# Eighty-odd more products without use in TensorE's waits, in a kernel of eight transformer stages

**Profile.** How to read it: one execution, slowest core, us unless ns; L and a number is a source line. 1 busy time by engine, 2 the same in 40 slices (tenths; PEclk the granted TensorE clock), 3 DMA queues, 4 the chain that set the end, 5 groups by cost and what they waited for, 6 DMA issues and landing times. The chain is left out here.

```text
span 2354.3 us, 29279 instructions
## 1 busy us (share of the span) xinstructions
PE 2210.3 (94%) x11084; PEld 1804.7 (77%) x11084; DVE 1819.5 (77%) x2179; ACT 1489.7 (63%) x1879; POOL 34.7 (1%) x53
## 2 busy tenths in 40 slices
PE   8889999899899997998999798999999999999996
PEld 6767888696678886866887567888888888888885
DVE  2578999655889997756553667888898888989897
ACT  3438888532488885533443454777787777877774
POOL 0000000000000000000000000000000000000000
PEclk9979999899799999999999898999999999999999
DMA  8269999544599986515661208998998989989892
GB/s 289 76 243 354 357 354 349 186 131 151 213 364 349 352 319 187 157 37 197 220 216 67 58 1 329 333 393 324 336 380 322 394 324 346 370 328 388 323 360 90
DMA packets 315296, 621.87 MB, mean 264 GB/s; under 512 B 13436, under 2 KB 108380, under 8 KB 315152
## 3 DMA queue, kind: packets, MB, share of 16 engines
q1 hardware_dynamic: 310848, 608.43, 72.3%
q0 software_dynamic: 3872, 11.28, 1.6%
q10 hardware_dynamic: 432, 0.23, 0.1%
HBM read 618.84 MB, written 1.06 MB: 263 GB/s over the span
## 5 line engine op out<-in xcount | busy, mean ns | idle before, releaser
L952 DVE TENSOR_TENSOR block_lo<-gu_raw,block_hi 128x1024 fp32r<-128x1024 f32 x396 | 468.7, 1221 | 56.6 <-ACT block_hi L864 49.7
L864 ACT CAST block_hi<-gu_raw 128x1024 fp32r<-128x1024 f32 x396 | 410.1, 1051 | 73.0 <-PE ps L759 39.1
L759 PE MATMUL ps<-block_hi,xe_hi 128*128 128x512 f32 x792 | 314.2, 397 | 0.6 <-DVE xe_lo L977 0.6
L759 PE MATMUL ps<-block_hi,xe_lo 128*128 128x512 f32 x792 | 309.7, 391 | 0.0
L759 PE MATMUL ps<-block_lo,xe_hi 128*128 128x512 f32 x792 | 309.2, 390 | 0.0
L1341 DVE TENSOR_TENSOR block_lo<-gu_raw,block_hi 128x1024 fp32r<-128x1024 f32 x256 | 298.6, 1219 | 9.2 <-ACT block_hi L1229 7.5
L952 DVE TENSOR_TENSOR block_lo<-dn_raw,block_hi 128x1024 fp32r<-128x1024 f32 x198 | 235.3, 1223 | 38.9 <-ACT block_hi L864 35.2
L1229 ACT CAST block_hi<-gu_raw 128x1024 fp32r<-128x1024 f32 x256 | 252.3, 1049 | 10.6 <-PE ps L1090 9.5
L864 ACT CAST block_hi<-dn_raw 128x1024 fp32r<-128x1024 f32 x198 | 203.8, 1049 | 39.3 <-PE ps L759 36.5
L1090 PE MATMUL ps<-block_hi,pair_x 128*128 128x512 f32 x512 | 205.5, 401 | 0.0
L1090 PE MATMUL ps<-block_lo,pair_x 128*128 128x512 f32 x512 | 202.2, 395 | 0.0
(11 more groups left out here) (447 smaller groups left out, 3956.3 us busy)
## 6 DMA issues: line engine op xcount, KB each, us to landing
gu_raw<-moe_w_gate SPq DMA_DIRECT2D x99, 1024.0 KB, 8.4
gu_raw<-moe_w_up SPq DMA_DIRECT2D x99, 1024.0 KB, 8.4
dn_raw<-moe_w_down SPq DMA_DIRECT2D x99, 1024.0 KB, 9.2
gu_raw<-w_gate SPq DMA_DIRECT2D x64, 1024.0 KB, 7.5
gu_raw<-w_up SPq DMA_DIRECT2D x64, 1024.0 KB, 7.5
dn_raw<-w_down SPq DMA_DIRECT2D x64, 1024.0 KB, 7.5
gu_raw<-even_w_in SPq DMA_DIRECT2D x12, 1024.0 KB, 11.0
gu_raw<-ffn_w_gate SPq DMA_DIRECT2D x11, 1024.0 KB, 5.5
```

The lines of the kernel that those rows point to most:

```text
L759: mm = pe.matmul(PS[:, part, :], (B.xehi, B.xelo)[pa][e % 2][:, k, :], (B.whi, B.wlo)[pw][:, b, (k % 2) * 512:(k % 2 + 1) * 512], start=(k ...
L864: nc.scalar.copy(B.whi[:, wide_buffer(ph, block), :], src).then_inc(s.dn_hi if block[2] == 2 else s.gu_hi, 1)
L952: nc.vector.tensor_tensor(B.wlo[:, b, :], wide_raw(ph, *block)[0], B.whi[:, b, :].bitcast(F32), SUB).then_inc(s.dn_lo if block[2] == 2 els ...
```

**Timings so far.**

| what | before |
|---|---|
| median of 3 runs | 2359.99 us (2358.86 to 2360.7) |
| profiled execution, its own time | 2356.7 us, span 2354.3 us |
| mean granted clock of TensorE | 0.963 of full |
| TensorE busy, weight loads | 2210.3 us (94%), 1804.7 us (77%) |
| VectorE, ScalarE, GpSimd busy | 1819.5 (77%), 1489.7 (63%), 34.7 us (1%) |
| DMA | 621.87 MB, mean 264 GB/s |

**Computes.**

```python
def first_block(x, mem, ...):            # twice
    z = x @ w_in                         # 1024 -> 1536, then 2048
    tok = spatial_gating(gelu(z...)) or short_conv_mixer(z...)
    xa = memory_cross_attention(q, mem, w_kv[i])
    x = layer_norm(ALPHA * x + concat([tok, xa]) @ w_out[i])
    f = grouped_moe(x, ...)              # router, 16 experts of width 512, top 2 in one of 4 groups
    x = layer_norm(ALPHA * x + f)

def second_block(x, ...):
    # layer 0: gated linear attention and differential attention, 4 heads each
    x = _layer_norm(ALPHA * x + _even_mixer(x, ...))
    x = _layer_norm(ALPHA * x + _swiglu(x, w_gate, w_up, w_down))        # width 2816
    # layer 1: latent attention, 16 heads
    x = _layer_norm(ALPHA * x + _mla_mixer(x, ...))
    x = _layer_norm(ALPHA * x + _moe_swiglu(x, router_w, ...))           # 8 experts of width 2816, top 2
```

**Modification.** At the places below, TensorE gets further products of the identity with a constant, 512 columns wide. They are issued ahead of a wait, or right behind one, and their results are used by nobody. Three new waits tell when the bank they write is free (`pickT_out` at an expert's turn, `probT` and `all_taken` in mixers). All other work, its order and its data stay.

```diff
 # pe_idle_work(pe, bank, count); end of F's last unit
         pe_turn(pe, ph, last)
+        pe_idle_work(pe, 3, 2)
         pe_down(pe, ph, last)
 # pe_pair_turn, packed experts
         pe.wait_ge(s.gut_out, 2 * (x0 + e) + 2)
+        if e == 1:
+            pe.wait_ge(s.pickT_out, 2 * (ph.experts // 2 * ph.r + 2))
+        if e in (1, ph.experts - 1):
+            pe_idle_work(pe, 1, 2)
 # pe_packed_phase
         pe_pair_pickT(pe, ph, 3)
+        pe_idle_work(pe, 7, 4)
         pe.wait_ge(s.xe_lo, 2 * j0 + 2)
...
+        pe_idle_work(pe, 1, 2)
         pe_pair_scatter(pe, ph, E - 1)
 # pe_router, all three expert stages
+        pe_idle_work(pe, 7, 2)
         pe.wait_ge(s.xT_ready, ph.n_xT)
...
         mm.then_inc(sem("logits"), 1)
-        pe_idle_work(pe, 7, 1)
+        pe_idle_work(pe, 7, 6 if isinstance(ph, Packed) else 3)
         pe.wait_ge(sem("chosen"), ph.r + 1)
...
         pe.matmul(PS[:, ph.lg_bank + 1, 2 * E:3 * E], ones, M[:, 1, :], ...).then_inc(sem("counted"), 1)
+        pe_idle_work(pe, 7, 1)
 # pe_before_turn, after each stage
-        if not isinstance(ph, Mixer):
-            pe_idle_work(pe, 0, 5)
+        if isinstance(ph, Packed):
+            pe_idle_work(pe, 0, 8)
+        elif not isinstance(ph, Mixer):
+            pe_idle_work(pe, 0, 7)
         else:
-            pe_idle_work(pe, 0 if ph.kind == "even" else piece_bank(ph, len(ph.pieces)), 3)
+            pe_idle_work(pe, 0 if ph.kind == "even" else piece_bank(ph, len(ph.pieces)), 5)
 # pe_piece(..., idle=0), behind its waits for the bank
+        pe_idle_work(pe, b, idle)
 # out_product: M0, M1, M3
+            pe_idle_work(pe_, 4, 2)
             for n in range(2):
                 pe_piece(pe_, ph, k0 + n, cat_halves, turned=False, all_read=(n == 0))
 # M1, piece 1
-                pe_piece(pe_, ph, 1, (x_hi, x_lo), turned=True)
+                pe_piece(pe_, ph, 1, (x_hi, x_lo), turned=True, idle=3)
 # M0
+                all_taken(pe_, ph, 2)
+                pe_idle_work(pe_, 2, 2)
                 all_taken(pe_, ph, out_at)
...
                 mm.then_inc(sem("mixed"), 1)
+                pe_idle_work(pe_, 2, 2)
                 pe_.wait_ge(sem("tok"), 1)
 # M2
             pe_.wait_ge(sem("probT"), b0 + h + 1)
+            if h == 3:
+                pe_idle_work(pe_, 6, 2)
...
-            pe_piece(pe_, ph, 4, x, turned=False)
+            pe_piece(pe_, ph, 4, x, turned=False, idle=4)
...
             pe_att(pe_, 0)
+            pe_.wait_ge(sem("probT"), b0 + 2)
+            pe_idle_work(pe_, 6, 2)
             pe_gla_scores(pe_, 0)
 # M3
             pe_first_piece(pe_, ph, (x_hi, x_lo), turned=False, all_read=True)
+            pe_idle_work(pe_, 2, 4)
             all_taken(pe_, ph, 1)
```

More of the change, by code:

```diff
@@ L1983, in weights, with pe_piece @@
         return B.gu[ph.slots[k]][:].rearrange("p k c -> p (k c)")[:, 0:kd * cols].rearrange("p (k c) -> p k c", k=kd)
-    def pe_piece(pe, ph, k, xt, turned, all_read=False):
+    def pe_piece(pe, ph, k, xt, turned, all_read=False, idle=0):
         p = ph.p0 + k
```

**Predicted.** TensorE, busy 94% of the span, loses some 87 us to its clock. Packed routers 10, third about 5, episodes 13, less overruns about 8 and loads perhaps 2: minus 18 us, so 2,342 us, range 2,328 to 2,358.

**Outcome.** Faster: a run takes 0.84% less time than it did.

| what | before | after |
|---|---|---|
| median of 4 runs | 2359.43 us (2355.85 to 2360.7) | 2339.72 us (2332.77 to 2340.89) |
| ratio, with its 95% interval | | 0.9916 [0.9901, 0.993] |
| span of the profiled execution | 2354.3 us | 2338.6 us |
| mean granted clock | 0.963 | 0.986 |

The account below looks back on a forecast made before the run.

Parts of the forecast that it names:

- the mechanism: At TensorE's waits, some 84 products without use, about 72 us, go into about 144 us idle and keep the clock full.
- the routers': Three routers: gathers, counts, logits and first expert's products at full clock; two packed routers give 10 us, the third about 5.
- the shorter episodes: Some eleven low-clock episodes of 3 to 9 us, like that at 444, give 1 to 2 us each, together 13.
- The third router: The router besides the two packed ones was to give back about 5 us.
- Six products behind the logits: First router's gap of 5.6 us: six products fit in 5.2 at full clock; at half they need 10.3.
- The two products ahead of the turn and the two ahead of the logits: In the first router, they close waits of about 2 us each, so the full clock was expected behind them.
- The strongest counter-case: Clock falls anyway; router fills overrun by 4.6 us, 70 other products by a quarter microsecond each; near 2,375 us; slower: 0.12.
- Overruns: Fills longer than their waits take back about 8 us of the gain.
- the forecast had 0.9: One product without use takes about 0.9 us of TensorE at full clock, about 1.7 at half.

**Why the prediction was right in its sum and wrong in where the gain lies.**

The forecast was 2,342 us, a gain of 18 us; measured were 2339.7 us and 19.8 us (0.9916 of before, 0.9901 to 0.993). The direction and the mechanism hold: the granted clock rose from 0.963 to 0.986, the 84 products went mostly into idle time, and what TensorE does behind a filled wait runs at 2.4 GHz instead of 1.2. Two terms of the sum were off in opposite directions, the routers' (too large) and that of the shorter episodes (too small), so that the sum came within 2 us of the measured gain is in part luck.

**The main cause.** The gain comes from places where everything waits for TensorE: the turns and scatters at the second and the last experts (an expert's turn is the 16 small products that turn its gate and up results), the ends of the feed-forward stages and the turns of x behind them. With only the 22 fills there the kernel took 0.994 of before [0.9918, 0.9963], 14.2 us of the 19.8. In the first packed stage the step from the second expert's turn to the third's fell from 21.4 to 18.4 us and the end of the stage, from the last expert's turn to the turn of x, from 24.81 to 20.85, since the clock no longer falls at their waits of 2.4 to 2.7 us (in the second packed stage that end took 20.5 us before as well); the turns of x behind the packed stages fell from 3.67 to 1.97 us. The first and the fourth mixer add 3.8 and 2.8 to 4.3 us. The forecast had 13 us for "some eleven shorter episodes" at 1 to 2 us each. That term was too small: the ends alone gave more, and single episodes gave 3 to 4 us where the clock had fallen.

**The step that failed: what the routers give back.** The forecast took the gathers at half clock (8 in 1.91 us), halved them, and came to 15 us for three routers, VectorE keeping 2 us in each packed one. The gathers did halve, to 1.05 us. But from the turn of x to the first expert's product the first router fell only from 29.60 to 28.96 us and the second rose from 29.97 to 30.23; up to the point where the first expert's gate and up results are turned both had taken 46.54 us and took 46.43 and 46.65. VectorE works there without a break from the choice of experts to the low halves of the first pair, and 6 us of that are the overflow lists (the tokens beyond an expert's capacity), behind which the low halves stand. They were ready at about 155.2 us, 7 us after the gathers. So VectorE kept nearly all of the gain, not 2 of 7 us. Taking the lists out showed it: it shortened that part of each packed stage by 2.8 us in the kernel before and by 5.7 and 5.9 us in the changed one, and the whole kernel by 6.1 and 11.3 us. The third router, put at 5 us, gave 0.3: from the turn of x to the first expert's product it took 23.37 us instead of 23.69. With only the 37 router fills the kernel took 0.9973 of before [0.9961, 0.9985], 6.4 us instead of 15, and the profiled execution with them shows none of it in the packed routers (46.69 and 46.64 us). The busy count of VectorE before, 17.84 of 20 us, had hinted at it: a chain that is nearly always busy leaves its neighbour little to shorten.

**Fills that nearly fit.** Six products behind the logits were put at 5.2 us, if the clock was full. They took 6.6 (135.21 to 141.85 us), as the clock was at 0.58 of full from 134 to 138 us, and ended about 0.6 us later than VectorE's choice (about 141.2). The two products ahead of the turn and the two ahead of the logits were to keep the clock full there; they did not quite. The strongest counter-case, each such fill at half rate throughout and 4.6 us late, did not come.

**Fills that don't.** Overruns were put at 8 us spread over the rest. Two fills alone make up most of it: the three products in the second mixer's piece 1 and the four in the third's piece 4 stand where TensorE did not wait at all, and cost 2.1 and 3.0 us in the trace. Without them the kernel took 0.9881 of before [0.9859, 0.9903], 28.1 us faster instead of 19.8. That is 0.7 to 0.8 us for each product in the trace, where the forecast had 0.9. The forecast had roughly the price and not the place; the group of 25 fills inside the mixers, taken alone, makes the kernel 4.7 us slower (1.002 [1.0007, 1.0034]), though in the first and the fourth mixer they save 3.8 and 2.8 to 4.3 us.

**Where the other two thirds of the clock went.** The mean granted clock gave back 54 us of full-rate time, and the profiled span shows 16. The two packed routers were at half clock for about 27 us each before and are for about 10 now, as windows of 2 us show, which is 8.5 us of full-rate time each, and up to the turn of the first expert's results they returned 0.1 and -0.1 us. That is the largest piece found, 17 us; the two fills that stand in no wait are the second, 5 us. The remaining 16 us were not followed place by place. The wide stage's router changed little: its stretch at half clock went from some 20 to some 14 us, but its gathers ran 8 in 1.91 us in the changed kernel too, and the last stage took 929.75 us, as before.

**What stays open.** The three groups alone add up to 15.9 us (6.4 + 14.2 - 4.7), less than the 19.8 of all; the intervals allow that. A fill may also need the waits behind it filled: with the mixers' fills alone the first packed stage took 6.7 us more in the one trace of them. That this is the reason is not shown. Which part of the routers' 6.4 us lies in which place was not found. Nor was it found why the clock stayed full behind the unfilled wait ahead of the second expert's turn in three cases of eight.

**What to carry to other kernels.**

Fill a wait of TensorE to keep its clock only where TensorE's own work behind the wait is what the others wait for; where another engine's chain runs through without a break, the full clock buys next to nothing until that chain is shortened, and then the two together give more than either alone. Read each wait's place from the timeline, not from the line of a helper that many pieces share: one piece too late and the fill is paid in full, here 0.7 to 0.8 us for each product of 512 columns. Take the groups of such a change apart, since one that is faster in sum (19.8 us) held fills at two places that cost 5 us in the trace and about 8 by the ratios.

**What the runs showed of the hardware that was not expected.**

The stretches at half clock move from one profiled execution to the next in places that the edits don't touch. The step from the last expert but one to the last in a packed stage took 13.7 to 13.9 us in ten of the sixteen such steps of the eight profiled executions, 15.3 to 15.4 in five, with and without the change's fills, and 17.0 in one, in the first packed stage with the mixers' fills alone, where the granted clock was at half from about 427 to 434 us. The wait of 2.35 to 2.37 us ahead of the second expert's turn, with no fill in it, was followed by half clock in five of eight cases and by full clock in three. So a stage's difference of 1 to 3 us in one pair of traces says little, and ratios over many runs decide. The Trainium skill's page "TensorE: Matmul & The Clock Gate", in Part 1, says that the number of slow products at a kernel's start differs between runs of one kernel, since the window in which the activity is watched runs free of the program. The runs here show a spread of times, though not its cause: ten of them of the kernel with only the mixers' fills lay between 2359.1 and 2367.8 us. The same page's section "HAM oscillation — how this bites in real kernels" says that a wait ahead of each group of products, there for a DMA, brings the slow clock back each time. The traces agree in part, here with waits for VectorE: the wait of 2.37 us ahead of the second expert's turn, with the products behind it at half rate in the kernel before, is such a place, but not each time.
